# Gate and up of a layer's feed-forward from seven block products per pair of groups, with one of the four weight sums on VectorE and three on GpSimd

### Which function is being tuned?

```python
DEPTH, SEQ, D_MODEL, D_FF = 2, 256, 1024, 2816

def _swiglu(x, w_gate, w_up, w_down):
    return (jax.nn.silu(x @ w_gate) * (x @ w_up)) @ w_down

for l in range(DEPTH):
    x = x + 0.5 * _swiglu(_rms_norm(x, norm_ffn1[l]), ffn1_w_gate[l], ffn1_w_up[l], ffn1_w_down[l])
    ...                      # mixer: recurrent heads, attention heads, convolution, output product
    x = x + 0.5 * _swiglu(_rms_norm(x, norm_ffn2[l]), ffn2_w_gate[l], ffn2_w_up[l], ffn2_w_down[l])
```

### What does the change do?

In the four feed-forwards of the first two layers the first group stays as it was. The other ten are taken in five pairs. For a pair, the normed tokens are a 2 x 2 block matrix (128 tokens by 512 of the inner dimension), and gate and up together another (512 of the inner dimension by 512 columns of gate, or of up). Their product is formed by the Winograd form of Strassen's scheme: seven block products, in the order 1, 2, 6, 5, 7, 3, 4, each of four chunks by three passes of 512 columns, with tokens stationary and weights moving. Products 6, 5 and 3 are added in the PSUM bank of product 1, after ScalarE has copied the state before out of it; product 4 is added in that of 7. Four sums of weight tiles are needed per pair: GpSimd forms the first, second and fourth (`t1`, `others`), VectorE the third (`sum_3`). Four sums of token blocks are formed once per feed-forward on GpSimd (`x_sums`). The hidden values now lie with tokens on the partitions and are turned by TensorE (`turn`), eight transposes of 128 x 128 per pair, before the down product, whose matmuls are as before. The seven products' tiles go through a ring of three staged pairs, the down tiles through a fourth; the added pair lies where the mixer's projections lie. The last layer is as before.

```diff
-OUT_KINDS = ["down", "up", "gate", "down"]
+OUT_KINDS = ["down", "up", "gate", "extra"]
...
+RING = ("extra", "down", "gate")
+TILE_KIND = "up"
+P1, P2, P6, P5, P7, P3, P4 = range(7)
+T_SLOTS = ("gate0", "up0", "gate0", "mix", "gate1", "up1", "up0")
+NOT_LAST = {P1: 1, P2: 2, P5: 3}
+SUMS = {P5: 1, P6: 2, P4: 3}
...
+        def t_use(s, i):
+            n = 7 * (s - 1) + i
+            kind = RING[n % 3]
+            return kind, n // 3 + (kind == FIRST_KINDS["gate0"])
...
+        def quarter(w, l, k, s):
+            return w[bass.ds(l, 1), k * 512:(k + 1) * 512, 512 * s - 256:512 * s + 256]\
+                .rearrange("a (c p) n -> p (a c) n", p=P)
...
+            for s in range(1, SUPER + 1):
+                if s > 1:
+                    tile(2 * s - 1)
+                sp.wait_ge(S["t_sum"], 3 * s + 15 * f + past["t_sum"])
+                if s < SUPER:
+                    gate(0, s + 1)
+                tile(2 * s)
+                if s < SUPER:
+                    up(0, s + 1)
+                    up(1, s + 1)
+                    gate(1, s + 1)
...
-        def pe_ffn(pe, uses, f, n_norm, last="gate", raw=True, front=False, order=HALVES, turns=None, by_half=False):
+        def pe_layer_ffn(pe, uses, f, n_norm, front=False, order=HALVES, turns=None):
...
+            def quarter_product(s, i, bank, acts, first):
+                kind, _ = t_use(s, i)
+                if i in NOT_LAST:
+                    pe.wait_ge(S["t_split"], 3 * (s - 1) + NOT_LAST[i] + 15 * f + past["t_split"])
+                else:
+                    tile_ready(pe, uses, T_SLOTS[i], t_fill(s, i))
+                w = [t_[:, :].rearrange("p (c n) -> p c n", n=512) for t_ in staged[kind]]
+                for c in range(4):
+                    mm = product(pe, psum[bank][:, :], lambda p_: acts[p_][:, c, :], lambda p_: w[p_][:, c, :],
+                                 first and c == 0, c == 3, skip_group_check=True)
+                mm.then_inc(used[kind], 1)
...
+            def p6(s):
+                copied(3 * s - 2)
+                if s == 1:
+                    x_ready(3)
+                quarter_product(s, P6, 0, xt["x6"], False)
+            def p5(s):
+                copied(3 * s - 1)
+                quarter_product(s, P5, 0, xt["x5"], False)
+            def p7(s):
+                if s > 1:
+                    added(4 * s - 4)
+                else:
+                    pe.wait_ge(S["summed"], 4 * f + 2 + past["summed"])
+                quarter_product(s, P7, 1, xt["x7"], True)
+            def p3(s):
+                copied(3 * s)
+                if s == 1:
+                    x_ready(4)
+                quarter_product(s, P3, 0, xt["x3"], False)
+            def p4(s):
+                added(4 * s - 1)
+                quarter_product(s, P4, 1, own_half(1, 1), False)
...
+            def turn(s, t):
+                made(2 * s + t)
+                if (s, t) == (1, 0):
+                    pe.wait_ge(S["summed"], 4 * f + 4 + past["summed"])
+                ff_made(2 * s + t - 1)
+                for j in range(4):
+                    mm = pe.transpose(psum[3][:, j * P:(j + 1) * P], held[t][:, j * P:(j + 1) * P], ident)
+                mm.then_inc(S["ff_turned"], 1)
...
+            first_group_products()
+            for s in range(1, SUPER + 1):
+                p1(s)
+                if s == 1:
+                    p2(s)
+                    down(0)
+                else:
+                    turn(s - 1, 1)
+                    down(2 * s - 3)
+                    p2(s)
+                p6(s)
+                p5(s)
+                if 1 < s < SUPER:
+                    down(2 * s - 2)
+                p7(s)
+                p3(s)
+                p4(s)
+                turn(s, 0)
+            down(2 * SUPER - 2)
+            turn(SUPER, 1)
+            last_downs()
...
+            def copy(s, n, i):
+                t_done(act, uses, s, i)
+                if (s, n) == (1, 1):
+                    act.wait_ge(S["prod_done"], GROUPS * f + 1 + past["prod_done"])
+                act.activation(held[n], psum[0][:, :], ACT.Copy).then_inc(S["p_copied"], 1)
+            def silu_of(s, t):
+                act.wait_ge(S["c_added"], 4 * s - 2 + 2 * t + 20 * f + past["c_added"])
+                act.activation(held[t], held[t], ACT.Silu, scale=rstd[:, 6 + t:7 + t]).then_inc(S["silu_done"], 1)
+            def high_ff(s, t):
+                act.wait_ge(S["ff_turned"], 2 * s - 1 + t + 10 * f + past["ff_turned"])
+                act.activation(ff_view(0, s, t), turned_view(), ACT.Copy).then_inc(S["ff_high"], 1)
...
+            high_x("x5", (1, 1), 1)
+            high_x("x7", (1, 0), 2)
+            high_x("x6", (0, 0), 3, -1.0)
+            high_x("x3", (0, 1), 4)
+            if uses.layer + f == 0:
+                act_bias_row(act)
+            for s in range(1, SUPER + 1):
+                if uses.layer + f == 1 and s < 3:
+                    act_bias_out(act, 2 * uses.layer + s - 1)
+                if s > 1:
+                    high_ff(s - 1, 0)
+                    silu_of(s - 1, 1)
+                copy(s, 0, P1)
+                if s > 1:
+                    high_ff(s - 1, 1)
+                high_of(s, P6)
+                high_of(s, P5)
+                if s > 1:
+                    high_tile(2 * s - 2)
+                high_of(s, P7)
+                silu_of(s, 0)
+                copy(s, 1, P6)
+                high_of(s, P3)
+                copy(s, 2, P5)
+                high_of(s, P4)
+                high_tile(2 * s - 1)
+                if s < SUPER:
+                    high_of(s + 1, P1)
+                    high_of(s + 1, P2)
+            high_tile(2 * SUPER)
+            high_ff(SUPER, 0)
+            silu_of(SUPER, 1)
+            high_ff(SUPER, 1)
...
+            def added(s, n, i, bank, to):
+                t_done(dve, uses, s, i)
+                dve.tensor_tensor(held[to], psum[bank][:, :], held[to], ALU.add).then_inc(S["c_added"], 1)
+            def gate_0(s):
+                dve.wait_ge(S["p_copied"], 3 * s - 2 + 15 * f + past["p_copied"])
+                added(s, 1, P2, 2, 0)
+            def up_1(s):
+                dve.wait_ge(S["p_copied"], 3 * s + 15 * f + past["p_copied"])
+                added(s, 2, P7, 1, 2)
+            def gate_1(s):
+                added(s, 3, P4, 1, 1)
+            def sum_3(s):
+                dve.wait_ge(S["t_sum"], 3 * s - 2 + 15 * f + past["t_sum"])
+                dve.wait_ge(loaded["up1"], uses.now("up1", s - 1) * 16)
+                dve.tensor_tensor(slot["gate1"][:, :], slot["gate1"][:, :], slot["up1"][:, :], ALU.add)\
+                   .then_inc(S["c_added"], 1)
+            def product_of(s, t):
+                dve.wait_ge(S["silu_done"], 2 * s + t + GROUPS * f + past["silu_done"])
+                if t == 0:
+                    t_done(dve, uses, s, P3)
+                else:
+                    dve.wait_ge(S["c_added"], 4 * s - 1 + 20 * f + past["c_added"])
+                dve.scalar_tensor_tensor(held[t], held[2] if t else psum[0][:, :], -1.0, held[t], ALU.mult, ALU.mult)\
+                   .then_inc(S["prod_done"], 1)
+            def low_ff(s, t):
+                dve.wait_ge(S["ff_high"], 2 * s + t + GROUPS * f + past["ff_high"])
+                dve.tensor_tensor(ff_view(1, s, t), turned_view(), ff_view(0, s, t).bitcast(F32), ALU.subtract)\
+                   .then_inc(S["ff_ready"], 1)
...
+            for s in range(1, SUPER + 1):
+                if s > 1:
+                    gate_1(s - 1)
+                    low_ff(s - 1, 0)
+                    product_of(s - 1, 1)
+                    low_of(s, P2)
+                    low_ff(s - 1, 1)
+                sum_3(s)
+                low_of(s, P6)
+                if s == 1:
+                    gate_0(s)
+                low_of(s, P5)
+                if s > 1:
+                    low_tile(2 * s - 2)
+                    gate_0(s)
+                low_of(s, P7)
+                low_of(s, P3)
+                if s == SUPER:
+                    up_1(s)
+                low_of(s, P4)
+                if s == SUPER:
+                    product_of(s, 0)
+                low_tile(2 * s - 1)
+                if s < SUPER:
+                    up_1(s)
+                    low_of(s + 1, P1)
+                    product_of(s, 0)
+            gate_1(SUPER)
+            low_tile(2 * SUPER)
+            low_ff(SUPER, 0)
+            product_of(SUPER, 1)
+            low_ff(SUPER, 1)
...
+            def t1(s):
+                staged_(3 * s - 3)
+                if f and s == 1:
+                    pool.wait_ge(S["mix_low"], 5 + past["mix_low"])
+                landed("gate0", s)
+                landed("gate1", s - 1)
+                inc(pool.tensor_tensor(T_FROM["mix"], slot["gate0"][:, :], slot["gate1"][:, :], add))
+            def others(s):
+                landed("up1", s - 1)
+                staged_(3 * s - 2)
+                sums(3 * s - 2)
```

(105 more changed lines are left out.)

534 lines of the change are left out of this document (318 added, 216 removed).

### What did one profiled run look like?

The page is one execution under the profiler, slowest core; times in us unless marked ns, Lnnn a source line. Parts: engine busy times, 40 slices in busy tenths (PEclk is TensorE's granted clock), DMA queues, the critical chain, the costliest instruction groups (busy, mean ns, idle before and its releaser), DMA issues.

```text
span 1389.5 us, 24785 instructions
## 1 busy us (share of the span) xinstructions
PE 1361.1 (98%) x9701; PEld 1181.9 (85%) x9701; DVE 975.5 (70%) x1312; ACT 737.4 (53%) x1050; POOL 162.0 (12%) x158
## 2 busy tenths in 40 slices
PE   9999999999999999999999999999999999999997
PEld 7888889987888888888888987888888998788885
DVE  6666666766776666766666766686666675898887
ACT  6444467464654445644447655464444444755553
POOL 3000000197000000000000059300000033000000
PEclk9999999999999999999999999899999999999999
DMA  9856264113385645755529120466563953456540
GB/s 338 264 194 196 96 199 150 60 65 119 126 262 186 192 138 183 257 189 182 181 67 296 54 92 30 128 202 193 183 198 102 296 191 114 148 194 211 190 142 31
DMA packets 170483, 230.57 MB, mean 166 GB/s; under 512 B 4687, under 2 KB 151815, under 8 KB 170149
## 3 DMA queue, kind: packets, MB, share of 16 engines
q1 hardware_dynamic: 167920, 223.75, 49.2%
q10 hardware_dynamic: 1877, 5.59, 1.0%
q0 software_dynamic: 608, 0.12, 0.1%
HBM read 228.39 MB, written 2.63 MB: 166 GB/s over the span
## 4 chain that ended last, share of the span: by engine, by line
PE 89%; DVE 5%; ACT 3%; issue 1%; POOL 1%; DMA 1%; ACTq 0%; POOLq 0%; SPq 0%; DVEq 0%
PE bank L478 37%; PE bank L646 27%; PE bank L650 14%; PE bank L1502 3%; DVE down_lo L463 1%; ACT down_hi L458 1%; PE bank L601 1%; PE bank L1178 1%; PE bank L1168 1%; PE bank L1369 1%; PE bank L1309 1%; DMA w_gate<-in_ffn_w_gate_dram 1%; DVE up_lo L463 0%; DVE gate_lo L463 0%; PE bank L929 0%
## 5 line engine op out<-in xcount | busy, mean ns | idle before, releaser
L646 PE MATMUL bank<-hT,up_hi 128*128 128x512 f32 x880 | 220.8, 393 | 0.0
L463 DVE TENSOR_TENSOR down_lo<-w_down,down_hi 128x2048 fp32r<-128x2048 f32 (+1 forms) x65 | 147.7, 2273 | 93.5 <-ACT down_hi L458 93.5
L725 ACT ACTIVATE work<-bank 128x256 f32<-128x256 f32 x176 | 66.9, 384 | 258.2 <-PE bank L650 257.9
L646 PE MATMUL bank<-hT,gate_hi 128*128 128x512 f32 x800 | 199.8, 392 | 0.0
L458 ACT ACTIVATE down_hi<-w_down 128x2048 fp32r<-128x2048 f32 (+1 forms) x65 | 123.6, 1902 | 115.9 <-PE bank L478 115.9
L646 PEld LDWEIGHTS bank<-hT,up_hi 128*128 128x128 f32 x880 | 158.2, 189 | 29.2 <-issue 0.6
L463 DVE TENSOR_TENSOR up_lo<-w_up,up_hi 128x2048 fp32r<-128x2048 f32 x72 | 164.2, 2280 | 16.6 <-ACT up_hi L458 16.5
L463 DVE TENSOR_TENSOR gate_lo<-w_gate,gate_hi 128x2048 fp32r<-128x2048 f32 x64 | 146.9, 2296 | 36.7 <-ACT gate_hi L458 36.7
L646 PEld LDWEIGHTS bank<-hT,gate_hi 128*128 128x128 f32 x800 | 146.9, 188 | 28.6 <-DVE gate_lo L463 0.3
L478 PE MATMUL bank<-down_hi,ff_hi 128*128 128x512 f32 x400 | 156.2, 391 | 0.0
L478 PE MATMUL bank<-down_lo,ff_hi 128*128 128x512 f32 x400 | 156.2, 391 | 0.0
(11 more groups left out here) (379 smaller groups left out, 2312.0 us busy)
## 6 DMA issues: line engine op xcount, KB each, us to landing
w_up<-in_ffn_w_up_dram SPq DMA_DIRECT2D x44, 1024.0 KB, 5.4
w_down<-in_ffn_w_down_dram SPq DMA_DIRECT2D x44, 1024.0 KB, 5.2
w_gate<-in_ffn_w_gate_dram SPq DMA_DIRECT2D x43, 1024.0 KB, 5.4
w_up<-in_w_in_dram SPq DMA_DIRECT2D x12, 1024.0 KB, 9.3
w_gate<-in_w_up_dram SPq DMA_DIRECT2D x11, 1024.0 KB, 5.1
w_up<-in_w_up_dram SPq DMA_DIRECT2D x11, 1024.0 KB, 5.1
w_down<-in_w_down_dram SPq DMA_DIRECT2D x11, 1024.0 KB, 4.9
w_down<-in_w_in_dram SPq DMA_DIRECT2D x9, 1024.0 KB, 8.4
```

Source lines behind the costliest of these rows:

```text
L463: dve.tensor_tensor(staged[kind][1][:, 0:cols], slot[sl][:, 0:cols], staged[kind][0][:, 0:cols].bitcast(F32), ALU.subtract).then_inc(split ...
L646: pe.matmul(bank[:, :], w[0][:, c, at], hpair[:, :, c, :], start=c == 0, stop=False)
L725: act.activation(to[:, q, j * SEQ:(j + 1) * SEQ], psum[2 * q + j][:, SEQ:], ACT.Copy)\
```

### How long did it take before?

| what | value |
|---|---|
| median of 3 runs | 1386.77 us (1385.81 to 1391.53) |
| profiled execution, span | 1389.5 us |
| TensorE busy | 1361.1 us, 98% |
| VectorE busy | 975.5 us, 70% |
| ScalarE busy | 737.4 us, 53% |
| GpSimd busy | 162.0 us, 12% |
| granted TensorE clock | 9 or more tenths in all slices but one (8) |
| chain that ended last | TensorE 89%, VectorE 5%, ScalarE 3% |

### What happened to the run time?

Change in run time: +18.4%.

The changed kernel takes 1643.8 us (1639.78 to 1647.81) against 1389.15 us for the kernel before, now the median of four runs: a ratio of 1.184, 95% interval 1.180 to 1.188. It was forecast at 1392 us.

What follows compares the result with a forecast made beforehand. TensorE was taken to bound the feed-forwards: 31.4 us of work plus 2.2 us of waiting per pair gained nothing in 16 pairs, and four openings cost about 4 us each less 2 saved, giving 1392 us, range 1364 to 1424.

Steps and rivals of the forecast that it cites:

- GpSimd 15 us and VectorE 28 us per pair: Side work per pair: VectorE's splits, weight sum and small operations 28 us, GpSimd's three sums 15 us; all fit.
- the chain to product 5: VectorE's queue from the end of the fourth product to the start of the fifth: 17.0 us against TensorE's 14.8.
- TensorE's own work: Per pair of groups: matmuls 3.0 us less, transposes added, falling to about 31.4 us.
- Four transposes: Half of the eight transposes added per pair on TensorE; the eight were estimated at 1.0 us.
- The wait ahead of product 5: TensorE's wait before the fifth product in each pair: 2.2 us on top of 31.4 us of its own work.
- the forecast's 33.6 us: Period of a pair, 31.4 + 2.2 us: nothing gained in 16 pairs.
- The opening pairs: Four opening pairs: sums of x and bunched splits add about 4 us each less the 2 saved; the first also waits.
- the case put against it: Splits run far enough ahead that only the copy's 1 us is paid: period 32.3 us, time near 1366 us.

### Why was the prediction wrong?

The forecast was 1392 us (1364 to 1424); the kernel took 1643.8 us, 18% more than before.

- **The main cause: while GpSimd sums weights, VectorE's operations with both inputs in SBUF stand still.** The forecast gave GpSimd 15 us and VectorE 28 us per pair and let them run beside each other. In the trace VectorE's 2048-column weight sum takes 6.34 us when a GpSimd sum of 4.63 us starts 0.45 us ahead of it, and 2.28 us when GpSimd's sums are cut to one column. With them cut the kernel took 1451.6 us, 192 us less, with 181 us less of VectorE's busy time for the same operations. Putting 53 full-size GpSimd additions back that nobody waits for cost 116 us again, with 116 us more of VectorE's busy time. This is the step that failed: the term was left out of the sum. The trace of the kernel before had a sign of it: while GpSimd was at additions one behind the other, the first of 1.81 us at 285.79 us, two VectorE operations of 128 columns that began at 286.35 us took 2.37 us together, and two of the same kind at 297.26 us took 0.92 us (they scale by a column, so they are of another kind than the splits).
- The Trainium skill, "SBUF — State Buffer", section "SBUF: two separate sides", calls the pair of ports that the two engines share "an **exclusive lock**, not a bandwidth split", held for the whole instruction by whichever begins first: a GpSimd operation, or, against a GpSimd operation that reads SBUF, a VectorE operation with two SBUF inputs. This trace agrees: 6.34 us is the 4.18 us that were left of GpSimd's sum and then 2.16 us, and operations with an input from PSUM ran through at 0.69 us.
- **Where the stretch counts in a later pair: the chain to product 5.** The forecast followed VectorE's queue from the end of product 4 to the addition ahead of the silu and the copy that product 5 waits for, and had 17.0 us there where TensorE's own work is 14.8 us. Without GpSimd's sums it measured 148.24 - 132.17 = 16.07 us, with TensorE's own work 14.77 us. In the changed kernel the same stretch is 1230.77 - 1208.86 = 21.91 us; the weight sum alone is 4.06 us longer and the second hidden product 1.59 us. So the chain was the right one, and the durations put into it were not.
- **The clock, left out too.** Behind waits of 2.42 and 3.17 us product 5 ran at a granted clock of 0.50 and took 5.29 us. Where only 1.30 us were idle it ran at 1.00 and took 151.15 - 148.24 = 2.91 us. The 5.84 us of the chain and these 2.38 us make 8.2 of the 8.7 us by which the pair of 41.41 us exceeds that of 32.69 us.
- **TensorE's own work was right.** It was reckoned at 31.4 us per pair and measured 31.39 us busy with the sums cut. Four transposes take 132.53 - 132.17 = 0.36 us, 0.7 us a pair and not 1.0 us. The wait ahead of product 5 was put at 2.2 us a pair and is 1.3 us, so the period without GpSimd's sums was 32.69 us and not the forecast's 33.6 us. The period before was 90.43 - 57.20 = 33.23 us, from the first matmul of one pair to that of the next; the forecast read 33.40 us off a window that was a little longer, so its 33.6 us would have been a loss of 0.4 us a pair.
- **The opening pairs were mis-sized, and over half of the loss lies there.** The forecast gave the first pair of each feed-forward about 2 us net and a little more for the very first. By the trace the four of them, each from the matmuls just ahead of product 1 to the end of product 4, took 52.6, 64.8, 65.1 and 64.3 us where the same work took about 27.8 us before: 136 us lost, 34 us each. Of these 136 us, 73 us went with GpSimd's weight sums cut to one column (173.8 us for the four), 15.5 us more with its sums of x cut too (158.3 us), and 47 us were left with no sum on GpSimd at all. In the very first opening of that last kernel TensorE waits 2.94, 5.82, 0.95, 0.69 and 2.16 us for splits, a copy and an addition, and the two products behind the first two waits start at a granted clock of 0.50. That kernel took 1428.6 us in all, 37 us over the one before: the later pairs gave back 0.6 us each at best, 4 to 5 us over the sixteen, and the two mixers between the feed-forwards took 7 us less. In the last opening of the changed kernel TensorE waits 9.32, 3.66 and 10.75 us for splits, behind VectorE operations of 512 columns that take up to 4.55 us.

TensorE's three waits in the last opening of the changed kernel, on the timeline:

```profile
1117.54 0.77 PE L524 MATMUL bank<-down_hi,hT 128*128 128x512 f32 x1 [9.32 <-DVE down_lo L1119]
1125.51 0.80 PE L524 MATMUL bank<-up_hi,ff_hi 128*128 128x512 f32 x1 [3.66 <-DVE up_lo L509]
1144.37 0.76 PE L524 MATMUL bank<-gate_hi,x_hi 128*128 128x512 f32 x1 [10.75 <-DVE gate_lo L1119]
```

The GpSimd sum and the VectorE multiplication of 512 columns, both of its inputs in SBUF, that meet at the start of it, from the timelines of the two engines. The multiplication ends 0.54 us after the sum; with no sum on GpSimd the four of its kind take 0.70 us in the mean, in the changed kernel 4.1 us:

```profile
1109.08 4.50 POOL L1254 TENSOR_TENSOR mix<-w_gate 128x2048 f32<-128x2048 f32 x1 [33.58 <-DMA w_gate<-in_ffn_w_up_dram]
```

```profile
1109.57 4.55 DVE L1188 TENSOR_TENSOR work<-work 128x512 f32<-128x512 f32 x1
```

- **The range held none of this**, since both of its ends came from the order of the splits at their undisturbed lengths. The forecast's terms do not quite meet its number either: sixteen pairs at the old period and four openings at 2 us give 1395 us, at 33.6 us a pair 1398 us, and the case put against it, 32.3 us a pair, gives 1369 us with openings that cost nothing and 1377 us with them, not 1366 us. Against a miss of 252 us this is small.
- A later expectation failed on the same chain: all four sums on VectorE, each 2.28 us, were expected to bring 1450 to 1530 us and took 1603.6 us. Three of them stand in VectorE's queue ahead of what product 5 waits for and raise the period to 41.56 us, although VectorE is busy for 33.39 us of it.
- Two things stay open: how the last 76 us between the unread additions (1567.5 us) and the changed kernel (1643.8 us) divide between a smaller stretch and the wait for the sums themselves (ScalarE's waits that such a sum ended are 11.5 us in all in the changed kernel, VectorE has none), and whether an order exists in which GpSimd's sums meet only VectorE operations that read PSUM. The second was not tried.

### What carries over to other kernels?

Before giving SBUF-to-SBUF work to an idle GpSimd, add its time to VectorE's in that stretch wherever VectorE's operations have two SBUF inputs, and look where the sum falls in VectorE's queue. Cutting each GpSimd sum into four pieces did not help here (1645.7 against 1643.8 us): it only changed who waits. Fewer matmuls help by what the chain through the other engines lets through: here 1.8 us less TensorE work per pair became 0.6 us at best. Price the first round of a pipeline by itself: here four openings cost more than the sixteen pairs behind them. A wait of a few microseconds costs more than itself when TensorE's clock falls to 0.50 behind it.

### What did the runs show of the hardware?

- Which engine stands still goes by who begins. A split that starts 0.75 us after a GpSimd sum of 4.6 us takes 6.0 us in place of 2.28 us. The other way round, a GpSimd sum that starts while a split is at work takes 5.97 us in place of 4.6 us:

```profile
67.13 2.28 DVE L509 TENSOR_TENSOR up_lo<-w_down,up_hi 128x2048 fp32r<-128x2048 f32 x1
```

```profile
67.88 5.97 POOL L1254 TENSOR_TENSOR mix<-w_gate 128x2048 f32<-128x2048 f32 x1 [22.46 <-DMA w_gate<-in_ffn_w_up_dram]
```

- The handing over comes at an instruction's end: with each GpSimd sum made of four instructions of 512 columns VectorE's sum takes 2.8 us in the mean and not 6.1 us, and such a quarter takes 2.0 to 2.9 us in the mean in place of 1.27 us.
- A GpSimd addition of 2048 columns took 4.6 us and VectorE's 2.28 us, a ratio of 2.0. The Trainium skill, "GPSIMD Engine Reference", section "Elementwise — side-by-side cycle accounting", gives 4497 and 2293 ns for this size; the trace agrees. When both inputs of the GpSimd addition were the same tile it took 3.60 us.
